# Loading a token segment's branch outputs one segment earlier in the merge of a hybrid recurrent layer

**Trace summary.** The page is one execution under the profiler, slowest core; times in us unless marked ns, Lnnn a source line. Parts: engine busy times, 40 slices in busy tenths (PEclk is TensorE's granted clock), DMA queues, the critical chain, the costliest instruction groups (busy, mean ns, idle before and its releaser), DMA issues.

```text
span 1429.9 us, 28821 instructions; the slowest of 8 cores (1412.8 to 1429.9 us)
## 1 busy us (share of the span) xinstructions
PE 1073.3 (75%) x7250; PEld 609.4 (43%) x7379; DVE 875.5 (61%) x1826; ACT 859.5 (60%) x1640; POOL 767.8 (54%) x999
## 2 busy tenths in 40 slices
PE   3556788887877767687687878764869995969954
PEld 2343444444444434354444535433735442424442
DVE  3556989899999658788687898852513221211212
ACT  4735888788888757677576787775011242432434
POOL 3324787778778658668576877754411221322213
PEclk9668999999999789999898999986579997988977
DMA  9511433525234225325322621362366212131122
GB/s 213 143 27 30 72 61 45 84 48 87 43 66 77 45 60 92 68 31 102 83 68 61 109 55 36 87 127 76 102 232 222 78 59 88 59 113 35 60 74 89
DMA packets 90287, 118.19 MB, mean 83 GB/s; under 512 B 10665, under 2 KB 63017, under 8 KB 88850
## 3 DMA queue, kind: packets, MB, share of 16 engines
q1 hardware_dynamic: 78098, 92.71, 23.9%
q0 software_dynamic: 12032, 23.63, 11.9%
HBM read 112.16 MB, written 38.27 MB: 105 GB/s over the span
## 4 chain that ended last, share of the span: by engine, by line
PE 42%; issue 15%; DVE 12%; ACT 12%; POOL 8%; DMA 7%; SPq 1%; POOLq 1%; DVEq 0%; ACTq 0%; another core or an unknown queue 0%
PE ps L943 16%; PE ps L552 4%; PE ps L961 4%; PE ps L559 4%; DVE s_cv L1548 3%; DMA s_s<-sgS 3%; DVE s_rw L1649 2%; DMA s_xt<-xp 2%; DMA s_gx<-go_scratch 2%; PE ps L701 2%; PE ps L692 1%; PE ps L874 1%; ACT s_yT L1209 1%; ACT L1249 1%; POOL s_lo L2170 1%
## 5 line engine op out<-in xcount | busy, mean ns | idle before, releaser
L1548 DVE SCALAR_TENSOR_TENSOR s_cv<-ps,s_vecs,s_cv 128x509 f32<-128x509 f32 (+2 forms) x288 | 212.9, 739 | 20.1 <-ACT s_cv L1085 17.6
L552 PE MATMUL ps<-s_xn,s_gw 128*128 128x512 bf16 x482 | 138.9, 411 | 42.6 <-DVE s_zc L1554 24.9
L1829 DVE SCALAR_TENSOR_TENSOR s_ms<-s_ms,ps 128x512 f32<-128x512 f32 (+1 forms) x80 | 47.9, 607 | 188.3 <-PE ps L943 181.2
L1209 ACT CAST s_yT<-ps 128x512 bf16<-128x512 f32 x192 | 111.9, 583 | 83.5 <-PE ps L701 81.6
L1649 DVE TENSOR_TENSOR s_rw<-ps,s_p2I 128x512 bf16<-128x512 f32 x196 | 134.0, 683 | 44.4 <-PE ps L692 43.9
L2205 POOL TENSOR_TENSOR s_mgd<-s_ms 128x512 bf16<-128x512 f32 (+1 forms) x40 | 44.0, 1104 | 190.2 <-DVE s_ms L1829 190.2
L559 PE MATMUL ps<-s_xn,s_gw 128*128 128x512 bf16 x492 | 136.3, 400 | 1.6 <-issue 0.2
L943 PE MATMUL ps<-s_xn,s_mw 128*128 128x512 bf16 (+1 forms) x626 | 125.8, 353 | 12.6 <-DMA s_mw<-mw_scratch 11.8
L1378 ACT ACTIVATE s_ms<-ps 128x512 f32<-128x512 f32 (+1 forms) x80 | 40.4, 533 | 151.0 <-PE ps L943 150.8
L943 PE MATMUL ps<-s_lx,s_mw 128*128 128x512 bf16 (+1 forms) x315 | 69.1, 363 | 45.8 <-DMA s_gx<-go_scratch 45.4
L692 PE MATMUL ps<-s_nA,s_yT 128*128 128x128 bf16 x768 | 76.5, 224 | 31.4 <-ACT s_yT L1209 26.2
(11 more groups left out here) (319 smaller groups left out, 2935.8 us busy)
## 6 DMA issues: line engine op xcount, KB each, us to landing
s_Gr<-row_scratch SPq DMA_DIRECT2D x34, 256.0 KB, 4.2
s_Er<-row_scratch SPq DMA_DIRECT2D x34, 256.0 KB, 5.8
s_xt<-xp SPq DMA_DIRECT2D x16, 512.0 KB, 10.1
s_gw<-winr POOLq DMA_DIRECT2D x32, 256.0 KB, 7.5
s_mw<-mw_scratch SPq DMA_DIRECT2D x8, 1024.0 KB, 5.9
s_xr<-xp SPq DMA_DIRECT2D x16, 512.0 KB, 4.2
yp<-s_yt SPq DMA_DIRECT2D x16, 512.0 KB, 2.9
s_s<-sgS SPq DMA_DIRECT2D x24, 256.0 KB, 8.1
```

What stands on the lines that cost most here:

```text
L552: e.matmul(self.bank(b), lhsT=self.gw[h % 2][j][:, k, :], rhs=self.xn[:, k, s * 512:s * 512 + 512], start=(k == 0), stop=False)
L1209: e.copy(out=self.pick(self.yT, self.yTS, q)[:], in_=self.bank(3).rearrange(G3, t=128)).then_inc(*self.y_ok.up((q, k)))
L1548: ins = e.scalar_tensor_tensor(out=out[:, sh:512], in0=z[:, 0:512 - sh], scalar=w, in1=out[:, sh:512], op0=ALU.mult, op1=ALU.add)
```

**Starting point.**

- time, median of 3 runs: 1437.49 us (1429.79 to 1444.34)
- profiled execution, span of the slowest core: 1429.9 us
- the other cores in it: 1412.8 to 1426.5 us
- TensorE busy in the span: 1073.3 us (75%)
- s_lx and s_gx loads, issue to landing, median: 7.6 and 9.7 us
- TensorE busy and granted clock, 1130 to 1182 us: 51.74 of 52 us, 1.00
- the same, 1182 to 1208 us: 10.22 of 26 us, 0.67
- the same, 1208 to 1269 us: 60.68 of 61 us, 1.00
- the same, 1269 to 1296 us: 11.07 of 27 us, 0.68
- the same, 1296 to 1357 us: 60.74 of 61 us, 1.00
- the same, 1357 to 1375 us: 4.10 of 18 us, 0.67
- the same, 1375 us to the end: 33.41 of 55 us, 0.81

**Computes.**

```python
def hybrid_layer(x, ...):
    u = rms_norm(x, norm_pre)
    z = jnp.einsum('btd,de->bte', u, w_in)
    lru_x, lru_gate, gdn_qkv, gdn_gate, gdn_b, gdn_a, m_lru, m_gdn = jnp.split(z, offsets, axis=-1)
    ...                                        # the two recurrent branches
    lru_out = h.astype(x.dtype) * jax.nn.silu(lru_gate)
    gdn_out = o.reshape(B, T, GDN_VAL_W).astype(x.dtype)

    p_lru = jnp.einsum('bte,ed->btd', lru_out, w_br_lru)
    p_gdn = jnp.einsum('bte,ed->btd', gdn_out, w_br_gdn)
    merged = jax.nn.sigmoid(m_lru) * p_lru + jax.nn.sigmoid(m_gdn) * p_gdn
    y = jnp.einsum('btd,de->bte', merged, w_out)
    x_new = x + rms_norm(y, norm_post)
```

**Change tried.** In the loop over the 17 tiles in `sp_merge`, the loads of segment `i // 4 + 1`, which stood at i = 4 and 8 and 12 behind a wait for the last matmul of segment `i // 4 - 1`, become loads of segment `i // 4 + 2` at i = 0, 4 and 8, behind a wait for the last matmul of segment `i // 4`. The loads of segments 2, 3 and 4 are thus issued in front of the stores of tiles 0, 4 and 8, where they had stood in front of those of tiles 4, 8 and 12. No buffer, size or count of instructions changes.

```diff
         for i in range(NT):
-            if i % 4 == 0 and 2 <= i // 4 + 1 < 5:
-                e.wait_ge(self.mp_ok.s, self.mp_ok[(i // 4 - 1, 7, 1)])
-                self.sp_gl(e, i // 4 + 1)
+            if i % 4 == 0 and i // 4 + 2 < 5:
+                e.wait_ge(self.mp_ok.s, self.mp_ok[(i // 4, 7, 1)])
+                self.sp_gl(e, i // 4 + 2)
             b = i % 2
             e.wait_ge(self.yo_ok.s, self.yo_ok[i])
             e.dma_start(out=self.ydst(i), in_=self.yt[b][:]).then_inc(*self.d_y[b].up(i))
```

**Forecast.** TensorE was taken to set the merge's pace, stopped three times by late loads, 45.4 us in all. Gains of 18, 18 and 12 to 14 us, together about 49, took 1437.5 to 1388 us, range 1376 to 1400.

**Outcome.** Run time went down by 3.4%.

The kernel with the change took 1385.11 us (median of 4 runs, 1381.04 to 1389.97), the kernel before 1436.51 us (median of 4, 1429.79 to 1444.34). The ratio is 0.966, with a 95% interval of 0.963 to 0.970: faster by 51 us. The profiled execution has a span of 1379.6 us, and both profiles have core 6 as the slowest core. Its merge begins at the same time in both (first merge matmul at 1047.77 us before, 1047.46 us after), so all of the gain lies in the merge: 382.1 us (1429.9 less 1047.77) became 332.1 us. In the experiments further down some executions of a kernel came out 3 to 6% longer, with the cores of one die at a lower mean clock (the kernel before four times out of seven, 1480 to 1500 us; why is not shown here), so times and ratios there compare the others, and the intervals are wide.

The account below looks back on a forecast made before the run.

Parts of the forecast that it names:

- Segments 2 and 3: 18 us each: Starts of segments 2 and 3: 18.0 us gained in segment 2, 15.8 idle and 2.2 slow matmuls; segment 3 the same.
- The slow restart: Behind TensorE's stops in the merge: matmuls at a low clock go too, 2.2 us of segment 2's 18.0.
- Segment 4: 12 to 14 us: Start of segment 4: stop of 13.9 us goes, but ScalarE's last evictions delay the first output tile; gain 12 to 14.
- The sum: Whole merge: gains of segments 2, 3 and 4 together about 49 us, taking 1437.5 to 1388 us.
- the loads land over 50 us before they are asked for: Segments of about 69 us: a load of 10 us issued a segment earlier lands with over 50 us to spare.
- no store came later for them: SyncE's queue: no store waits for the moved load, as a segment's first finished tile comes well after the matmul awaited.
- the other side: Merge, TensorE unbroken for 240 us: clock might fall to 0.81, costing 57 us more, time 1445 us; no separate chance given.

**Why the prediction was right.**

**The cause.** The gain of 51 us (1436.5 to 1385.1 us, ratio 0.966) is three stops of TensorE that went, with the slow matmuls behind them: in the kernel before it stood 15.8, 15.7 and 13.9 us at the starts of segments 2, 3 and 4, waiting for loads of the branch outputs, and after the change it does not stand for them at all. The stops came from the order of the queue of SyncE: each load stood behind the store of the last output tile made in the segment before, which is ready only when TensorE has already gone on to the next segment. With the loads moved up by that one store and no further, the kernel took 1382.5 us (the kernel before 1433.6 to 1446.0 us beside it), and the time from the start of segment 2 to the first output tile in segment 4 (the merge span from here on), on the mean of the cores, was 143.9 us as with the whole change, from 192.8. That the loads go out a whole segment ahead brings nothing more.

**How late, and what it costs.** The place of the issue against the first gate matmul of segment 2, and the stop behind it, on the slowest core of each kernel:

| issue of s_gx against the first gate matmul | stop | kernel |
|---|---|---|
| 9.60 us after it | 15.78 us | before |
| 2.80 us ahead | 2.33 us | one store earlier, but waiting for the last branch matmul of segment 1 |
| 7.66 us ahead | none | one store earlier |
| 64.5 us ahead | none | the change |

The load took 8.6 to 9.7 us in these four and has 3.45 us of gate matmuls to hide in, so by estimate (9.7 less 3.45) it must go out some 6 us ahead of the segment. The Trainium skill, "DMA: Bandwidth & Descriptors", Rules for kernel authors, says to issue a transfer early and wait for it late; the table agrees, and shows how little early was enough.

**Segments 2 and 3: 18 us each.** The prediction read from the pitch of the blocks that segment 2 would give 18.0 us, 15.8 of them idle and 2.2 slow matmuls, and took segment 3 to be the same. On the slowest core segment 2 fell by 18.04 us (87.10 to 69.06) and segment 3 by 18.81 us (87.88 to 69.07): behind its stop 3.1 us went to slow matmuls, not 2.2. TensorE's timeline before, at the two later boundaries:

```profile
1269.54 3.62 PE L943 MATMUL ps<-s_xn,s_mw 128*128 128x512 bf16 x16
1288.87 2.72 PE L943 MATMUL ps<-s_lx,s_mw 128*128 128x512 bf16 x6 [15.71 <-DMA s_gx<-go_scratch]
...
1357.42 1.06 PE L943 MATMUL ps<-s_xn,s_mw 128*128 128x128 bf16 x16
1372.38 1.01 PE L943 MATMUL ps<-s_lx,s_mw 128*128 128x128 bf16 x8 [13.90 <-DMA s_gx<-go_scratch]
```

With the change for segment 2 alone, only that segment became short (86.9 to 69.1 us on the mean of the cores), and two stops of 29.4 us together stayed.

**The slow restart.** The prediction counted the matmuls at a low clock behind a stop as part of the gain. That holds. With the loads as late as before and TensorE kept busy through the stops by matmuls of no use, the eight `s_lx` matmuls behind the first stop took 1.89 us instead of 3.57, and the merge span was 4.3 us shorter than before (188.5 us); the one execution took 1429.1 us, against 1433.6 us for the quickest of the kernel before beside it. Of the 48.9 us that the change took off that span, on the mean of the cores, 44.9 are idle stops. The slow matmuls behind the stops of segments 2 and 3 add 4.5 us, and segment 4 gives 0.5 us less than its stop, as new waiting for ScalarE there takes a little more than its slow matmuls had cost.

**Segment 4: 12 to 14 us.** It gave 14.03 us on the slowest core (19.93 to 5.90 us up to the first output tile), at the upper end, and 13.6 on the mean of the cores. The prediction had named ScalarE's work on the tile before as what would stand in the way. The chain of waits after shows it (start us, us, what): the last output tile made in segment 3 goes through ScalarE from 1321.38 us, ScalarE's evictions of the gates follow, and only then has TensorE banks for the output tile:

```profile
1321.38 0.59 ACT s_yt L1390
...
1323.29 1.28 ACT L1027
...
1326.56 0.45 ACT s_ms L1378 x2
1327.03 3.41 PE ps L961 x15
```

It costs 2.16 us of new waiting, which the matmuls that are no longer slow pay back on this core: 13.90 of the stop and 2.29 of slow matmuls less 2.16 is 14.03. From there to the last matmul both kernels take the same on that core, 37.6 us.

**The sum.** 18.04 + 18.81 + 14.03 is 50.9 us on the slowest core, and the forecast sum was 49, with 13 for segment 4; the terms that were taken too small are segment 3, by 0.8 us of slow matmuls, and segment 4, by 1.0 us. The merge as a whole gained 50.0 us, since the stretch ahead of segment 2 came out 0.9 us longer, 0.7 of it a short stop for a load in segment 0 that the kernel before did not have in its trace. What the prediction said around the sum held too: with the change the loads land over 50 us before they are asked for (segment 3: issued at 1193.5 us, asked for at 1255.5, taking under 10), and no store came later for them (that of tile 3 went out 7.9 us into segment 2 in both kernels).

**What was named as the other side did not come, and its figures were misread.** The prediction feared that TensorE, working 240 us without a break where it had 61 to 69, would be granted 0.81 of its clock. Three things in this were wrong. The kernel before already worked some 130 us without a stop, from 1054 us to its first stop, at full clock. The 240 us counted the stops themselves; the unbroken stretch after runs from 1054 to 1325 us, some 270 us. Each line gives the window, its length, TensorE's busy us, those of its weight loads, VectorE, ScalarE and GpSimd, the granted clock, the DMA share and GB/s, before and after:

```profile
1054.00:1182.00 128.00, 127.32 (x617) 61.28 (x629) 37.26 (x53) 34.47 (x56) 27.32 (x19) 1.00 0.37 128
...
1054.00:1321.00 267.00, 265.41 (x1247) 124.28 (x1273) 69.62 (x93) 94.86 (x152) 66.40 (x43) 1.00 0.34 112
```

And the 0.81 of the last stretch before was a mean over waits and both levels of the clock: 1.00 from 1380 to 1386 us, 0.66 from 1397 to 1402 us. With the change, from 1130 to 1300 us, the granted clock was 1.00 on every one of the eight cores. The Trainium skill, "TensorE: Matmul & The Clock Gate", Part 1, states that once three cores of a die run dense matmuls the clock falls to 13/16 for as long as the load lasts. The trace disagrees for this stage: eight cores, TensorE busy 169.2 to 170.0 of those 170 us on each, at full clock.

**What to carry to other kernels.**

In a queue that takes its instructions in order, look at what each load stands behind. A store waits for the end of a long path of other engines, and a load of the next stage must not follow the last store of this one. Work out the place from the trace: the load's time to land, less the work that the consumer can do without it, is how far ahead it must go out; one store earlier was enough here. Price a stop of TensorE with the matmuls behind it as well: here 2.2, 3.1 and 2.3 us on the slowest core after stops of 15.8, 15.7 and 13.9 us.

**What the runs showed of the hardware.**

- Not every stop was followed by slow matmuls, and its length alone does not tell which. Where the load was freed from the store but still waited for the last branch matmul of the segment, a stop of 2.33 us on one core was followed by eight matmuls of 128x512 in 3.48 us, and one of 2.05 us on another by eight in 3.47 us. But a stop of 1.73 us was followed by eight in the usual 1.89 us, with a granted clock of 1.00 around it, and so was one of 2.67 us, longer than both of the first (the trace has seven of its eight matmuls). What decides between them stays open:

```profile
1187.29 3.47 PE L943 MATMUL ps<-s_lx,s_mw 128*128 128x512 bf16 x8 [2.05 <-DMA s_gx<-go_scratch]
...
1260.87 1.89 PE L943 MATMUL ps<-s_lx,s_mw 128*128 128x512 bf16 x7 [2.67 <-DMA s_gx<-go_scratch]
...
1176.18 1.89 PE L943 MATMUL ps<-s_lx,s_mw 128*128 128x512 bf16 x8 [1.73 <-DMA s_gx<-go_scratch]
```

- Work added to an engine made the kernel quicker: 72 matmuls in each of three stops, whose results nobody used, took 4.3 us off the merge from the start of segment 2 to the first output tile of segment 4, nearly all of it in segments 2 and 3. The clock did not fall: it was 1.00 from 1182 to 1208 us there, and 0.67 from 1182 to 1208 us in the kernel before.
